# Depthwise convolution by 9 dense products over four interleaved time phases instead of 31 diagonal ones

## Chip, cores and metric

One Trainium2 chip, all 8 cores, one program on each. The metric is the device time in microseconds of the slowest core; lower is better. The median of three runs of the kernel before is 2750.61 us (2748.38 to 2758.83).

## The reference

One inference step of a decoder trunk of two layers over four prompts of 4096 tokens and 128 sample tokens, 1024 features. Layer 0 mixes by dilated attention, layer 1 by a convolution module; each is followed by a SwiGLU FFN. The convolution module is what matters here:

```python
def conformer_conv(h, w_pw1, b_pw1, w_dw, b_dw, ln_g, ln_b, w_pw2, b_pw2, buf):
    a, gate = jnp.split(h @ w_pw1 + b_pw1, 2, axis=-1)
    u = a * jax.nn.sigmoid(gate)
    ext = jnp.concatenate([prefix, u], axis=1)          # prefix: 30 rows of state or zeros
    z = depthwise_conv(ext, w_dw, width=31) + b_dw      # each channel by itself, along time
    z = jax.nn.silu(layer_norm(z, ln_g, ln_b))          # over the 1024 channels
    return z @ w_pw2 + b_pw2, ext[:, -30:]
```

## The kernel before

Each core owns half a prompt (2048 tokens), 32 tokens ahead of them as a halo, and 16 sample tokens. Everything is held transposed: channels on partitions in 8 chunks c of 128, tokens along the free dimension in 4 pieces p of 512 and a tail "T" (32 halo and 16 sample columns). `late_order()` writes out one list of steps, `LATE`, and each engine's program walks that list and does its part of every step, so the list fixes the order on each engine; semaphores (`Steps`) carry the dependences. PSUM banks are handed out in turn by `Banks` (here numbers 0 to 4 or fewer) and `fill` makes TensorE wait until a bank's last content is drained.

The convolution stage of layer 1 consists of these steps. `p1` (c, p), L921: 16 matmuls, value `pa` and gate `pg`; ScalarE takes the sigmoid into `gsb` (L1262), VectorE makes the glu and writes `uT` (L1595). `p1T`, L931, is the same for the tail, with `glu_tail` at L1603 and L1604. `sconv` is the convolution of the sample tokens on VectorE (`prodb` L1610, `tsm` L1613, `zs_f` L1615). All of `p1` comes first; then `z` (p, c), L942: for each of the 31 taps one matmul with a 128x128 diagonal matrix as weights over `uT` shifted by the tap. These matrices, `dg`, are built by GpSimd, one chunk at a time, as ident times the taps (L1829), in two buffers; a build waits for the conv two before it. VectorE evacuates z with its bias into `zf` (L1621), ScalarE makes `zb` and its square `zq` (L1278, L1279), and `ls` (L955, L957) sums both over the channels by a matmul with ones. `lst` turns sums into mean and reciprocal deviation (L1628 to L1632, ScalarE L1290 and L1292), `ln` subtracts and multiplies (L1636, L1640) and ScalarE's silu writes `zs` (L1296). `p2` (p, f), L975, is the second pointwise product; VectorE adds it to the residual `xr` (L1659) and ScalarE squares that (L1205) for the next norm, whose sums are `sum` (L854). The norm itself is `rstd` (ScalarE L1220, L1222), `mul` (VectorE, L1559) and `aff` (ScalarE, L1236). `bias` adds the second bias to `xr` on ScalarE (L1286). The stage ends with the first `gu`, gate and up of the FFN (L874). Before it stands `dn`, the down product of layer 0 (L897).

GpSimd's queue issues the weight loads (L1793, L1794 for the FFN, L1797 and L1798 for pw1, L1842 for pw2) in a written order between its builds; SP's queue loads constants and states and stores outputs (`vout` L1892, `convsT` L1923).

## Time and profile before

| | |
|---|---|
| median of the runs | 2750.61 us |
| profiled execution, time | 2737.51 us |
| its span, slowest core (6) | 2735.3 us |
| spans of the 8 cores | 2712.7 to 2735.3 us |
| mean granted TensorE clock | 0.950 to 0.958 |
| busy in the span: TensorE, VectorE, ScalarE, GpSimd | 2430.9, 989.0, 997.5, 405.3 us |

The profile is of one execution on its slowest core. Start times in it are microseconds from the span's start. A matmul's duration holds its way through the array, so back-to-back matmuls overlap; what one costs in a stream is the distance from start to start. Line numbers (L942) are those of the kernel before.

### The profile page before, as it was taken

The numbers are of one execution on the slowest core, as the hardware profiler recorded it, in microseconds if no ns is written. First come the engines' busy times: TensorE is split into PE (matmuls) and PEld (weight loads), VectorE is DVE, ScalarE is ACT, GpSimd is POOL, SyncE is SP. The second block draws the span as 40 slices with busy tenths as digits, with TensorE's granted clock in tenths as the row PEclk, the third lists the DMA queues.
The fourth block names the chain that finished last, engine by engine and source line by source line (L and its number), as shares of the span: only waits on it lengthen the run. The fifth ranks groups of instructions, "written<-read, shape, count | busy, mean of one in ns | idle before, by whom it ended". The sixth has DMA issues, their size and how long they took to land.

```text
span 2735.3 us, 52336 instructions; the slowest of 8 cores (2712.7 to 2735.3 us)
## 1 busy us (share of the span) xinstructions
PE 2430.9 (89%) x19746; PEld 1379.8 (50%) x19746; DVE 989.0 (36%) x1552; ACT 997.5 (36%) x2041; POOL 405.3 (15%) x420
## 2 busy tenths in 40 slices
PE   1489998799999999388999999997969879999997
PEld 0157776577767777234444444443424324444443
DVE  1634353335555455353311221343161342212222
ACT  2654644254554645145312231422342342212211
POOL 0000111111111111122101110133323101000100
PEclk7699999899999999599999999999989999999998
DMA  8446576664444443755545563772000025554643
GB/s 171 153 97 107 100 124 106 103 108 76 74 93 75 86 84 59 184 70 67 72 74 75 74 84 54 81 104 44 1 1 1 1 36 75 81 82 75 101 89 98
DMA packets 270482, 221.54 MB, mean 81 GB/s; under 512 B 49440, under 2 KB 240544, under 8 KB 269216
## 3 DMA queue, kind: packets, MB, share of 16 engines
q0 software_dynamic: 213312, 151.05, 40.2%
q1 hardware_dynamic: 56928, 67.14, 7.8%
q8 instruction: 166, 2.72, 0.4%
q14 instruction: 76, 0.62, 0.1%
HBM read 336.16 MB, written 33.02 MB: 135 GB/s over the span
## 4 chain that ended last, share of the span: by engine, by line
PE 79%; DMA 8%; DVE 6%; issue 3%; ACT 2%; POOL 1%; DVEq 0%; SPq 0%; ACTq 0%; POOLq 0%
PE ps_b L874 22%; PE ps_b L897 11%; PE ps_b L686 10%; PE ps_b L660 8%; PE ps_b L942 7%; PE ps_b L646 6%; DMA Kx<-ck 5%; PE ps_b L921 3%; PE ps_b L732 1%; PE ps_b L708 1%; PE ps_b L736 1%; PE ps_b L975 1%; PE ps_b L629 1%; DVE sq L1376 1%; DMA wst<-w_mod 1%
## 5 line engine op out<-in xcount | busy, mean ns | idle before, releaser
L874 PE MATMUL ps_b<-hF,wg 128*128 128x512 bf16 x1408 | 335.7, 381 | 10.0 <-ACT rstd L1220 6.8
L874 PE MATMUL ps_b<-hF,wu 128*128 128x512 bf16 x1408 | 333.7, 380 | 0.0
L897 PE MATMUL ps_b<-aT,wd 128*128 128x512 bf16 x1408 | 308.7, 379 | 0.0
L686 PE MATMUL ps_b<-wq,hT 128*128 128x128 bf16 x4736 | 306.0, 224 | 0.0
L686 PEld LDWEIGHTS ps_b<-wq,hT 128*128 128x128 bf16 x4736 | 292.8, 125 | 0.7
L1579 DVE TENSOR_TENSOR aT<-gsb,ps_b 128x512 bf16<-128x512 f32 x176 | 121.0, 688 | 463.6 <-PE ps_b L874 415.2
L660 PE MATMUL ps_b<-hT,wq 128*128 128x512 bf16 (+1 forms) x1216 | 285.1, 379 | 0.0
L1250 ACT ACTIVATE gsb<-ps_b 128x512 f32<-128x512 f32 x176 | 105.1, 597 | 356.9 <-PE ps_b L874 356.7
L1427 DVE TENSOR_TENSOR Pb<-Pf,Eb 128x512 bf16<-128x512 f32 x192 | 132.8, 692 | 271.0 <-ACT Pf L1126 265.9
L942 PE MATMUL ps_b<-uT,dg 128*128 128x512 bf16 x992 | 221.4, 383 | 4.5 <-DVE uT L1714 4.5
L874 PEld LDWEIGHTS ps_b<-hF,wu 128*128 128x128 bf16 x1408 | 138.1, 98 | 167.5 <-issue 2.4
L897 PEld LDWEIGHTS ps_b<-aT,wd 128*128 128x128 bf16 x1408 | 136.5, 98 | 162.4
L874 PEld LDWEIGHTS ps_b<-hF,wg 128*128 128x128 bf16 x1408 | 133.7, 98 | 164.4 <-issue 14.0
L1205 ACT ACTIVATE sqr<-xr 128x512 bf16<-128x512 f32 x128 | 80.4, 629 | 367.4 <-DVE xr L1535 333.6
L646 PE MATMUL ps_b<-hT,wq 128*128 128x512 bf16 (+1 forms) x960 | 190.7, 342 | 2.9 <-ACT hT L1067 2.9
L1762 POOL DMA_DIRECT2D Vx<-ck x96 | 68.3, 711 | 765.4 <-PE ps_b L781 573.9
L1535 DVE SCALAR_TENSOR_TENSOR xr<-ps_b,modT,xr 128x512 f32<-128x512 f32 x96 | 71.9, 750 | 293.3 <-PE ps_b L897 274.5
L1126 ACT ACTIVATE Pf<-ps_b 128x512 f32<-128x512 f32 (+2 forms) x216 | 121.0, 560 | 147.4 <-PE ps_b L708 129.9
L660 PEld LDWEIGHTS ps_b<-hT,wq 128*128 128x128 bf16 x1216 | 116.5, 99 | 113.3 <-issue 10.0
L942 PEld LDWEIGHTS ps_b<-uT,dg 128*128 128x128 bf16 x992 | 96.9, 98 | 125.0 <-issue 9.5
L1829 POOL TENSOR_TENSOR dg<-ident,wdw_sb 128x3968 bf16<-128x3968 bf16 x16 | 109.2, 6828 | 184.8 <-PE ps_b L942 184.8
L1446 DVE TENSOR_TENSOR acc<-ps_b,acc 128x512 f32<-128x512 f32 x128 | 113.3, 885 | 52.7 <-PE ps_b L736 51.7
(197 smaller groups left out, 2928.6 us busy)
## 6 DMA issues: line engine op xcount, KB each, us to landing
wst<-w_mod POOLq DMA_DIRECT2D x24, 1024.0 KB, 16.8
wg<-w_gate POOLq DMA_DIRECT2D x44, 512.0 KB, 7.0
wu<-w_up POOLq DMA_DIRECT2D x44, 512.0 KB, 9.2
wd<-w_down POOLq DMA_DIRECT2D x32, 704.0 KB, 6.5
wq<-wqkv POOLq DMA_DIRECT2D x24, 768.0 KB, 8.0
xstage<-xT SPq DMA_DIRECT2D x8, 2048.0 KB, 8.3
Kx<-ck POOLq DMA_DIRECT2D x96, 128.0 KB, 4.2
Vx<-ck POOLq DMA_DIRECT2D x96, 128.0 KB, 3.7
```

Of the source, the lines that this page charges most:

```text
L646: ins = pe.matmul(ps[:, :n], wq[b][:, k, 0:128], hT[:, k, t0:t0 + n], start=(k == 0), stop=(k == KC - 1))
L660: ins = pe.matmul(ps[:, :n], wq[b][:, k, 128:256], hT[:, k, t0:t0 + n], start=(k == 0), stop=(k == KC - 1))
L686: ins = pe.matmul(ps[:, qi * 128:(qi + 1) * 128], hT[:, k, tlo:tlo + 127 * r + 1:r], wq[b][:, k, 256:384], start=(k == 0), stop=(k == KC - 1))
L874: ins = pe.matmul(ps[:], wt[:, k, j % 2 * 128:j % 2 * 128 + 128], hcols(hF, p)[:, k, :], start=(k == 0), stop=(k == KC - 1))
L897: ins = pe.matmul(ps[:], wd[q % 2][:, j, :], aT[:, j, p % 2 * 512:p % 2 * 512 + 512], start=(j == 0), stop=(j == NJ - 1))
L942: ins = pe.matmul(ps[:], dg[i % 2][:, k, :], uT[:, c, 512 * p + 2 + k:512 * p + 514 + k], start=(k == 0), stop=(k == CW - 1))
L1126: act.activation(Pf[bi % 2][:, :cols], sc.of((u, j))[:, :cols], AF.Exp).then_inc(*sc.act.tick((u, j)))
L1250: act.activation(t[:], mm.of(key)[:], AF.Silu).then_inc(*mm.act.tick(key))
L1427: dve.tensor_tensor(pb[:].rearrange("p (s e q) -> p s e q", s=2, e=2), pf[:].rearrange("p (s e q) -> p s e q", s=2, e=2), band, ALU.mult). ...
L1446: dve.tensor_tensor(tok, ps.rearrange("p two (s q) -> p two s q", s=2), tok, ALU.add).then_inc(*nd.dve.tick((u, j)))
L1579: dve.tensor_tensor(aT[:, j, p % 2 * 512:p % 2 * 512 + 512], gsb[GATE_I[step] % 2][:], mm.of(("up", l, j, p))[:], ALU.mult).then_inc(*mm.d ...
L1829: pool.tensor_tensor(dg[i % 2][:], ident[:].unsqueeze(1).broadcast_to([128, CW, 128]), wdw_sb[:, c, :].unsqueeze(2).broadcast_to([128, CW, ...
```

## The change

The convolution is written over four interleaved time phases s (token = 4t + s). A tile of 128 partitions then holds 32 channels times 4 phases instead of 128 channels, and a tap between any two phases is a full block of the weight matrix: 9 dense 128x128 products of 256 columns (one per shift of t) give 1024 tokens of 32 channels. There are 32 channel groups g and two halves h of 1024 tokens; a step `z` (h, j) does the two groups 2j and 2j + 1 in one PSUM bank.

- The glu now writes `uT` sorted by phase in a buffer of one block (c, h), two buffers; the last 8 columns of the first half are kept in `carry`. The flag that blanks the halo is applied in each `glu_tail`.
- SP moves each block from `uT` to `uP` by 16 DMAs of 32 partitions x 264 elements (`to_phases`), and the result of silu, `zfb`, back to `zsN` by 16 DMAs per quarter of a half (`from_phases`).
- Stages are interleaved: `conv_order` runs 16 blocks B (h = B // 8, c = B % 8), each with `p1` for two pieces and the convolution of an earlier block (one before in the first half, two in the second). `p2` of both halves comes after all convolutions.
- GpSimd builds 32 weight sets of 2304 elements instead of 16 of 3968, two per block, between the weight loads of pw1, which have buffers of their own (`wpa`, `wpg`). `wp2` is loaded in four parts after the last `p1`. The first two weight pairs of the FFN of layer 1 are loaded after the last conv instead of one during `p2`.
- The LayerNorm works on 256 columns x 2 groups; its sums use a matrix that adds over the 32 channels of a phase. `p2` and its residual see tokens by phase, so `xr` is read and written at a step of 4 elements.
- The tail's norm ahead of the stage moves into the last down step.

The diff, cut to its core:

```diff
+        out.append(("dn", l, 2 * h, f))
+        if (l, h, f) == (0, 1, KC - 1):
+            out += [("sumT", s), ("rstdT", s), ("normT", s)]
+        out.append(("dn", l, 2 * h + 1, f))
...
+def conv_order(left, side):
+    def convolve(h, c):
+        out = []
+        for j in (2 * c, 2 * c + 1):
+            out += [("z", h, j)] + [("ls", h, j - 1)] * (j > 0)
+        return out
+    order = []
+    n_side = -(-len(side) // 6)
+    bias = [("bias", p, f) for p in range(4) for f in range(KC)]
+    for B in range(16):
+        h, c = B // KC, B % KC
+        first, second, extra = [("p1", c, 2 * h)], [("p1", c, 2 * h + 1)], []
+        if B == 0:
+            second = left + second
+        extra += side[B * n_side:(B + 1) * n_side]
+        if 1 <= B <= KC:
+            extra += bias[2 * B - 2:2 * B]
+        elif B >= 12:
+            extra += bias[16 + 4 * (B - 12):20 + 4 * (B - 12)]
+        if B == KC:
+            second += [("lsT",), ("lnT",)]
+        if B == KC + 1:
+            second = [("ls", 0, 15), ("lst", 0)] + [("ln", 0, j) for j in range(2)] + second
+            second += [("ln", 0, j) for j in range(2, 6)]
+        elif B in (KC + 2, KC + 3):
+            extra += [("ln", 0, 6 + 5 * (B - KC - 2) + j) for j in range(5)]
+        if h == 0:
+            second += [("p1T", c), ("sconv", c)]
+        conv = convolve(0, B - 1) if 1 <= B <= KC else convolve(1, B - KC - 2) if B >= KC + 2 else []
+        order += first + spread(second + conv, extra)
+    order += convolve(1, KC - 2) + convolve(1, KC - 1)
+    for h in range(2):
+        pairs = [(p, f) for f in range(KC) for p in (2 * h, 2 * h + 1)]
+        steps, rest = lagged([("p2",) + x for x in pairs], [("sum", "f1") + x for x in pairs], 3)
+        if h == 0:
+            order += steps[:1] + [("ls", 1, 15), ("lst", 1)] + spread(steps[1:], [("ln", 1, j) for j in range(16)])
+            order += rest + [("rstd", "f1", 0), ("rstd", "f1", 1), ("p2T",)]
+        else:
+            order += steps[:1] + [("sumT", "f1"), ("rstdT", "f1")]
+            order += spread(steps[1:], norm_chunks("f1", 0)[1:] + norm_chunks("f1", 1)[1:])
+    return order, rest
...
-            def conv(p, c):
-                i = p // 2 * KC + c
-                if p == 0 and c == 0:
-                    pe.wait_ge(*mm.dve.at(("pa", KC - 1, 3)))
-                    pe.wait_ge(*smp_conv.at("flag"))
+            def conv(h, j):
+                i = h * 16 + j
+                if j % 2 == 0:
+                    pe.wait_ge(*fwd[j // 2 % 2].at(h * KC + j // 2))
                 pe.wait_ge(*dg_done.at(i))
-                ps = fill(("z", p, c))
-                for k in range(CW):
-                    ins = pe.matmul(ps[:], dg[i % 2][:, k, :], uT[:, c, 512 * p + 2 + k:512 * p + 514 + k], start=(k == 0), stop=(k == CW - 1))
-                ins.then_inc(*mm.full.tick(("z", p, c)))
...
+            def norm_sums(h, j):
+                i = ZB_I[(h, j)]
+                if j == 0:
+                    pe.wait_ge(*ln_read.at(("m1", 2 + h)))
+                for x, t, ready in ((0, zb[i % 2], zb_done), (256, zq, zq_done)):
+                    pe.wait_ge(*ready.at((h, j)))
+                    for g2 in range(2):
+                        ins = pe.matmul(psum[5 + h][:, x:x + 256], cw[:, 1184:1312], t[:, g2, :], start=(j == 0 and x == 0 and g2 == 0),
+                                        stop=(j == 15 and x == 256 and g2 == 1))
+                ins.then_inc(*ln_full.tick((h, j)))
...
             def pw2(p, f):
+                h, i = p // 2, p % 2
+                if p == 0 and f % 2 == 0:
+                    pe.wait_ge(*wp2_ld[f // 2].at(f // 2))
...
+                    if f == 0 and i == 0 and k % 2 == 0:
+                        pe.wait_ge(*bwd[k // 2].at((h, k // 2)))
+                    ins = pe.matmul(ps[:], wp2[:, f // 2, k, f % 2 * 128:f % 2 * 128 + 128], zsN[h][:, k, 2 * i:2 * i + 2, :], start=(k == 0),
+                                    stop=(k == KC - 1))
...
+                B = p // 2 * KC + c
+                u = uT[B % 2]
                 ba, g = vec[:, V_BPW1 + c:V_BPW1 + c + 1], gsb[GATE_I[step] % 2]
+                by_phase, g_by_phase = mm.of(key)[:].rearrange("p (t s) -> p s t", s=4), g[:].rearrange("p (t s) -> p s t", s=4)
...
+                if i == 0 and B >= 2:
+                    dve.wait_ge(*fwd[B % 2].at(B - 2))
+                if p == 1:
+                    dve.scalar_tensor_tensor(carry[:, c], by_phase[:, :, 120:128], ba, g_by_phase[:, :, 120:128], ALU.add, ALU.mult)
+                elif p == 2:
+                    dve.tensor_copy(u[:, :, 0:8], carry[:, c])
+                elif p == 3:
                     dve.scalar_tensor_tensor(convst[:, c, :], mm.of(key)[:, 482:], ba, g[:, 482:], ALU.add, ALU.mult)
-                dve.scalar_tensor_tensor(uT[:, c, 32 + p * 512:32 + (p + 1) * 512], mm.of(key)[:], ba, g[:], ALU.add,
+                dve.scalar_tensor_tensor(u[:, :, 8 + i * 128:136 + i * 128], by_phase, ba, g_by_phase, ALU.add,
                                          ALU.mult).then_inc(*mm.dve.tick(key))
             def glu_tail(step, c):
                 key = ("pT", c)
                 ba, g = vec[:, V_BPW1 + c:V_BPW1 + c + 1], gsb[GATE_I[step] % 2]
                 dve.wait_ge(*mm.act.at(key))
+                dve.tensor_scalar(gflag[:], g[:, 0:32], flg[:, 0:1], None, ALU.mult).then_inc(*smp_conv.tick(("flag", c)))
...
-                dve.scalar_tensor_tensor(uT[:, c, 0:32], mm.of(key)[:, 0:32], ba, g[:, 0:32], ALU.add, ALU.mult)
...
+                dve.wait_ge(*smp_conv.at(("flag", c)))
+                dve.scalar_tensor_tensor(uT[c % 2][:, :, 0:8], mm.of(key)[:, 0:32].rearrange("p (t s) -> p s t", s=4), ba,
+                                         gflag[:].rearrange("p (t s) -> p s t", s=4), ALU.add, ALU.mult).then_inc(*mm.dve.tick(key))
...
+            def conv_bias(h, j):
+                key = ("z", h, j)
                 dve.wait_ge(*mm.full.at(key))
-                dve.tensor_scalar(zf[p % 2][:, c, :], mm.of(key)[:], vec[:, V_BDW + c:V_BDW + c + 1], None, ALU.add).then_inc(*mm.dve.tick(key))
...
+                dve.tensor_tensor(zf[:, 2 * j:2 * j + 2, :], mm.of(key)[:].rearrange("p (g t) -> p g t", g=2),
+                                  vP[:, 0, 2 * j:2 * j + 2].unsqueeze(2).broadcast_to([128, 2, 256]), ALU.add).then_inc(*mm.dve.tick(key))
...
+            def normalize(h, j):
+                z = zf[:, 2 * j:2 * j + 2, :]
+                dve.tensor_tensor(z, z, mean[:].unsqueeze(1).broadcast_to([128, 2, 256]), ALU.subtract).then_inc(*ln_dve.tick((h, "sub", j)))
+                dve.wait_ge(*ln_dve.at((h, "sub", j)))
+                if j == 0:
+                    dve.wait_ge(*ln_act.at((h, "rstd")))
+                dve.tensor_tensor(z, z, rln[:].unsqueeze(1).broadcast_to([128, 2, 256]), ALU.mult).then_inc(*ln_dve.tick((h, j)))
...
+                x = xr[:, f, h * 1024:(h + 1) * 1024].rearrange("p (t s) -> p s t", s=4)[:, 2 * i:2 * i + 2, :]
                 dve.wait_ge(*mm.full.at(key))
-                dve.wait_ge(*bias_done.at((p, f)))
-                dve.scalar_tensor_tensor(x, mm.of(key)[:], modT[:, 1, 16 + f, 0:1], x, ALU.mult, ALU.add).then_inc(*mm.dve.tick(key))
...
+            def load_block(B):
+                c = PW1_BLOCKS[B][1]
+                if B >= 2:
+                    pool.wait_ge(*block_used(B - 2))
+                pool.dma_start(out=wpa[B % 2][:], in_=w_pw1[:, :, c * 128:(c + 1) * 128]).then_inc(*wpa_ld[B % 2].tick(B))
+                pool.dma_start(out=wpg[B % 2][:], in_=w_pw1[:, :, D + c * 128:D + (c + 1) * 128]).then_inc(*wpg_ld[B % 2].tick(B))
...
             def diagonals(i):
-                c = i % KC
+                j = i % 16
                 if i >= 2:
-                    pool.wait_ge(*mm.full.at(("z", (i - 2) // KC * 2 + 1, (i - 2) % KC)))
-                pool.tensor_tensor(dg[i % 2][:], ident[:].unsqueeze(1).broadcast_to([128, CW, 128]),
-                                   wdw_sb[:, c, :].unsqueeze(2).broadcast_to([128, CW, 128]), ALU.mult).then_inc(*dg_done.tick(i))
+                    pool.wait_ge(*mm.full.at(("z", (i - 2) // 16, (i - 2) % 16)))
+                pool.tensor_tensor(dg[i % 2][:].rearrange("p g m (s c) -> p (g m s) c", s=4),
+                                   cw[:, j * 72:(j + 1) * 72].unsqueeze(2).broadcast_to([128, 72, 32]),
+                                   cw[:, 1152:1184].unsqueeze(1).broadcast_to([128, 72, 32]), ALU.mult).then_inc(*dg_done.tick(i))
...
+            pool.wait_ge(*quad_used(21))
+            load_block(0)
+            pool.wait_ge(*down_used(14))
+            load_block(1)
+            pool.wait_ge(*down_used(15))
+            pool.dma_start(out=cw[:], in_=wphase).then_inc(*cw_ld.tick("cw"))
+            pool.wait_ge(*cw_ld.at("cw"))
             diagonals(0)
             diagonals(1)
-            pool.wait_ge(*mm.full.at(("pT", KC - 1)))
-            for i in range(2):
-                pool.dma_start(out=wp2[i][:], in_=w_pw2[:, :, i * 512:(i + 1) * 512]).then_inc(*wp2_ld.tick(i))
-            for i in range(2, 2 * KC):
-                diagonals(i)
-            pool.wait_ge(*mm.full.at(("p2", 3, 3)))
+            for B in range(15):
+                if B + 2 < 16:
+                    load_block(B + 2)
+                if B == 14:
+                    pool.wait_ge(*block_used(15))
+                    for i in range(4):
+                        pool.dma_start(out=wp2[:, i, :, :], in_=w_pw2[:, :, i * 256:(i + 1) * 256]).then_inc(*wp2_ld[i].tick(i))
+                diagonals(2 * B + 2)
+                diagonals(2 * B + 3)
+            pool.wait_ge(*mm.full.at(("z", 1, 15)))
             load_quad(QUAD_I[("f", 1, 0, 0)])
+            load_quad(QUAD_I[("f", 1, 0, 1)])
...
+            def to_phases(B):
+                h, c = PW1_BLOCKS[B]
+                if h == 0:
+                    sp.wait_ge(*mm.dve.at(("pT", c)))
+                else:
+                    sp.wait_ge(*mm.dve.at(("pa", c, 3)))
+                    sp.wait_ge(*mm.full.at(("z", 0, 2 * c + 1)))
+                for q in range(4):
+                    for s in range(4):
+                        sp.dma_start(out=uP[s * 32:s * 32 + 32, 4 * c + q, :],
+                                     in_=uT[B % 2][q * 32:q * 32 + 32, s, :]).then_inc(*fwd[B % 2].tick(B if q == s == 3 else (B, q, s)))
+            def from_phases(h, i):
+                sp.wait_ge(*silu_done.at((h, 4 * i + 3)))
+                for q in range(4):
+                    for s in range(4):
+                        sp.dma_start(out=zsN[h][q * 32:q * 32 + 32, 2 * i:2 * i + 2, s, :],
+                                     in_=zfb[s * 32:s * 32 + 32, 8 * i + q:8 * i + q + 5:4, 0:256]).then_inc(
+                            *bwd[i].tick((h, i) if q == s == 3 else (h, i, q, s)))
             for step in LATE:
-                if step[0] == "y" and step[2] % 2 == 1:
+                if step[0] == "p1T":
+                    c = step[1]
+                    to_phases(c)
+                    sp.dma_start(out=convsT[c], in_=ext[c % 2][:]).then_inc(*ext_st[c % 2].tick(c))
...
+                elif step[0] == "p1" and step[2] == 3:
+                    to_phases(KC + step[1])
...
+                elif step[0] == "ln" and step[2] % 4 == 3:
+                    from_phases(step[1], step[2] // 4)
+                elif step[0] == "y" and step[2] % 2 == 1:
```

## Rows read from the trace of the kernel before

**Rows 1.** The page's first part: busy us (share of the span) x instructions.

```profile
PE 2430.9 (89%) x19746; PEld 1379.8 (50%) x19746; DVE 989.0 (36%) x1552; ACT 997.5 (36%) x2041; POOL 405.3 (15%) x420
```

**Rows 2.** The page's second part: tenths in 40 equal slices.

```profile
PE   1489998799999999388999999997969879999997
PEclk7699999899999999599999999999989999999998
DMA  8446576664444443755545563772000025554643
```

**Rows 3.** Window: us; busy PE, PEld, DVE, ACT, POOL (count); PEclk, DMA share, GB/s.

```profile
1729.00:2235.00 506.00, 427.07 (x2084) 189.13 (x2082) 192.84 (x268) 185.88 (x285) 139.03 (x50) 0.94 0.23 30
```

**Rows 4.** Timeline of TensorE: start, us, group; in brackets idle time before it.

```profile
1729.36 1.89 PE L921 MATMUL ps_b<-hF,wg 128*128 128x512 bf16 x8
1731.09 1.89 PE L921 MATMUL ps_b<-hF,wu 128*128 128x512 bf16 x8
1855.10 3.57 PE L921 MATMUL ps_b<-hF,wg 128*128 128x512 bf16 x8 [10.91 <-DVE uT L1595]
2007.30 0.59 PE L955 MATMUL ps_b<-zb,ones_b 128*128 128x512 bf16 x1 [13.82 <-ACT zb L1278]
2235.48 3.57 PE L874 MATMUL ps_b<-hF,wg 128*128 128x512 bf16 x8 [6.78 <-ACT rstd L1220]
```

**Rows 5.** TensorE by line and shape: busy us, mean ns, idle before.

```profile
L942 PE MATMUL ps_b<-uT,dg 128*128 128x512 bf16 x992 | 221.4, 383 | 4.5 <-DVE uT L1714 4.5
L660 PE MATMUL ps_b<-hT,wq 128*128 128x256 bf16 x64 | 8.3, 272 | 0.0
```

**Rows 6.** Timeline of VectorE and GpSimd around three builds.

```profile
1838.26 14.59 DVE L1610 TENSOR_TENSOR prodb<-ext,wdw_sb 128x496 f32<-128x496 f32 x1
1838.69 13.61 POOL L1829 TENSOR_TENSOR dg<-ident,wdw_sb 128x3968 bf16<-128x3968 bf16 x2
1987.48 5.95 DVE L1630 TENSOR_TENSOR rln<-mean 128x512 f32<-128x512 f32 x1
1993.54 0.69 DVE L1632 SCALAR_TENSOR_TENSOR rln<-ps_b,rln 128x512 f32<-128x512 f32 x1
1994.14 6.51 DVE L1636 TENSOR_TENSOR zf<-zf,mean 128x512 f32<-128x512 f32 x1
1993.20 6.91 POOL L1829 TENSOR_TENSOR dg<-ident,wdw_sb 128x3968 bf16<-128x3968 bf16 x1 [0.32 <-PE ps_b L942]
```

**Rows 7.** DMA issues: KB each and us to landing; GpSimd's issue; SP issuing vout.

```profile
wu<-w_pw POOLq DMA_DIRECT2D x16, 256.0 KB, 5.9
vout<-vst SPq DMA_DIRECT2D x168, 64.0 KB, 1.9
1744.52 0.88 POOL L1797 DMA_DIRECT2D wg<-w_pw  x1 [5.29 <-PE ps_b L921]
395.95 1.06 SPq L1892 DMA_DIRECT2D vout<-vst  x2
395.57 1.44 SPq L1892 DMA_DIRECT2D vout<-vst  x3
396.68 0.82 SPq L1892 DMA_DIRECT2D vout<-vst  x2
```

**Rows 8.** VectorE and ScalarE by line, in the stage; the strided accumulate.

```profile
L1595 DVE SCALAR_TENSOR_TENSOR uT<-ps_b,vec,gsb 128x512 bf16<-128x512 f32 x32 | 24.0, 749 | 45.1 <-ACT gsb L1262 43.6 <-PE ps_b L921 1.2 <-DVE zs_f L1615 0.2
L1640 DVE TENSOR_TENSOR zf<-zf,rln 128x512 f32<-128x512 f32 x32 | 22.2, 692 | 4.5 <-ACT rln L1292 1.0 <-DVE zf L1636 0.5
L1594 DVE SCALAR_TENSOR_TENSOR convst<-ps_b,vec,gsb 128x30 f32<-128x30 f32 x8 | 2.0, 248 | 19.0 <-ACT gsb L1262 19.0
L1610 DVE TENSOR_TENSOR prodb<-ext,wdw_sb x8: 674/676/14585, 1795.9 to 1866.2; 128x496 f32<-128x496 f32 x8
339.35 1.08 DVE L1446 TENSOR_TENSOR acc<-ps_b,acc 128x512 f32<-128x512 f32 x1 [0.29 <-PE ps_b L736]
L1262 ACT ACT_TABLE_LOAD x4 | 5.1, 1283 | 3.9 <-PE ps_b L921 3.8
```

315 lines of the change are left out of this document (139 added, 176 removed).

## The prediction

> **What bounds the kernel now.** I read five views in this order. The page's busy shares say that TensorE is busy 2430.9 of 2735.3 us [rows 1], so any work taken from it counts unless something else takes its place. The slices say where that is not so: near three quarters of the span the PE digit falls to 6 and 7 and the clock digits stay high, while the DMA digits fall to 0 to 2 [rows 2]. That is the convolution stage, and it has DMA engines to spare. The stage runs from the first pw1 matmul at 1729.36 to the first gate matmul of layer 1 at 2235.48 [rows 4]: 506 us. In it TensorE is busy 427 us, VectorE 193, ScalarE 186 and GpSimd 139 [rows 3].
>
> Priced at full clock the stage is shorter still. Eight 128x512 matmuls take 1.73 us from start to start, 0.216 us each [rows 4], which at 512 columns is the 2.4 GHz level. By counts, conv's with its row [rows 5], the others from the loops: pw1 512 x 0.216 = 110.6; its tail 8 x 0.41 = 3.3; conv 992 x 0.216 = 214.5; LayerNorm sums 64 x 0.216 = 13.8; pw2 256 x 0.216 = 55.3; square sums and small tails 10. Sum 407. So 99 us of the 506 are waits and matmuls at a lower clock, the two longest, 10.9 and 13.8 us, and the slow matmuls behind them are in the timeline [rows 4]. The 10.9 us one matters most for this change. There prodb, an operation of VectorE over two SBUF tiles, lasted 14.59 us instead of 0.67, exactly while GpSimd built two sets of diagonals (13.61 us). Later mean*mean lasted 5.95 and z-mean 6.51 us, each until a GpSimd operation ended, while an operation with a PSUM operand between them took 0.69 [rows 6]. So VectorE's SBUF-only operations stand still while GpSimd's tensor_tensor runs, and behind them everything else on VectorE.
>
> **TensorE.** Removed: 992 matmuls of 512 columns. Added: 2 halves x 32 channel groups x 9 = 576 of 256 columns. Price of one: below, half of 0.216 = 0.108; above, the 64 such matmuls of the K projection, 8.3 us / 64 = 0.129 [rows 5], which holds a tail per group of eight. Without those tails, (8.3/8 - 0.27)/7 = 0.110. I take 0.113: 65 us, bounds 62 and 74. The Trainium skill (TensorE: Matmul & The Clock Gate, Back-to-back issue gap) gives 262 cycles for 256 columns, 0.109 us: an estimate of 63 us by that page. LayerNorm sums become 128 of 256 columns, 14.5 us. Pw1, pw2 and the rest stay. TensorE's own floor for the stage: 110.6 + 3.3 + 65 + 14.5 + 55.3 + 10 = 259 us.
>
> **GpSimd.** 16 products of 3968 elements at 6.83 us (109 us) [rows 6] become 32 of 2304. By elements 6.82 x 2304/3968 = 3.96 us, 127 us in all; the other bound is 6.82 as today. I take 3.96, since the operation is long against any fixed part. A block then has 2 x 3.96 + two weight issues of 0.88 [rows 7] = 9.7 us of GpSimd. The order is what binds: in a block TensorE does pw1 (32 x 0.216 = 6.9), its tail (0.4), conv of the block before (36 x 0.113 = 4.1) and sums (0.9) = 12.3 us. The first conv product ends 2 us before the block does and releases one build, the second another; behind both stand the loads for the block after next. Counted from the block's end: -2 + 7.9 + 0.9 + 5.9 to landing [rows 7] = 12.7 us, against 12.3 at which TensorE wants them. A first small stall.
>
> **VectorE.** A block of the first half costs it two glu (0.75 each as now; the nearest operation with a 16-byte stride in f32, an accumulate of the same 512 elements, takes 1.08 against 0.69 for a dense multiply, so up to 1.1), the carry 0.25, the tail's small operations 0.7, the sample conv 1.9 with its waits, two evacuations of the same size as a glu 1.5, on average two norm multiplies 1.4 [rows 8]: 7.3 to 8 us. That fits in 12.3, but prodb, the flag product and the multiplies are SBUF-only and can each be caught by one or two builds, 4 to 8 us. Five PSUM banks let TensorE run on some 5 us. I take 14 us for blocks 2 to 7, between 12.7 and 7.6 + 7.9 + 0.4 = 16, and 13 for block 8. Blocks 9 to 11 hold the 32 normalize operations of the first half (32 x 0.69 = 22 us), statistics with ScalarE's chain (5), six glu and four evacuations (9), and 8 us of builds per block that they cannot pass. ScalarE also swaps between sigmoid and silu there at 1.28 us a table load [rows 8]. TensorE needs 31 us for these three blocks, the VectorE sum is near 58, and part of it drains into the later blocks: I take 46. Blocks 12 to 15 have nothing SBUF-only, 13 each.
>
> **The relayout.** 16 DMAs of 17 KB per block from SP. vout's issues are the nearest: each is 0.33 us, and of four in a row the second starts 0.38, the third 1.11 and the fourth 1.60 us after the first, 0.53 apart (0.38 to 0.73), landing 1.9 us after issue [rows 7]. That is 8.5 + 1.9 = 10.4 us (8 to 13.6). It starts about 1.3 us after the pw1 tail and is wanted by the next block's conv, one period after that tail: 12.3 - 1.3 - 10.4 leaves 0.6 us of cover, and 2.3 at the 14 us that I take for the block. Hidden, but barely; at 0.73 it costs 1 to 2 us a block. Block 1 has nothing in front: conv 0 starts at 7.7 + 1.3 + 10.4 = 19.4 and block 1 ends near 24.
>
> The Trainium skill (DMA: Bandwidth & Descriptors, Rules for kernel authors) warns that many transfers under 64 KB pay mostly overhead, and its Anatomy section puts a fixed 2.0 us on each. If that were paid one after another it would be an estimate of 33 us a block instead of 10.4. The rows show issue at 0.53 with landings overlapping, so I price it as a rival below, from rows.
>
> **After the last pw1.** Its end, X, frees wp2's place. TensorE has conv 10 to 15 left, 13.6 us of work. GpSimd has four builds left and four wp2 issues (3.6) in the middle: 2.2 + 7.9 + 3.7 + 7.9 = 21.7, then the last product: X + 24.7 with its sums. Then 16 pw2 groups of the first half (27.6 + sums) during which VectorE must do the statistics, 16 residuals with a strided x (0.75 + 0.4 = 1.15) and 32 x 0.69: 7.5 + 18.4 + 22 = 48 us, and only then the last 16 DMAs go: 48.5 + 10.4 = 59 us until the second half's pw2 can end its first group. Its cover, pw2 of the first half, is 10 or more us too short even after PSUM banks slow it. The second half: 27.6 + 3.4 + 2 at lower clock = 33.
>
> **Sum.** To the end of block 1 24; blocks 2 to 7 84; block 8 13; 9 to 11 46; 12 to 15 52: 219. End of conv 219 - 4.9 + 24.7 = 239. Pw2: 59 + 33. Stage 331 us against 506: 175 us less. Edits priced at nothing: the tail's norm of layer 1 moves between two down groups, covered by 22 matmuls, 4.75 us, against a chain of about 2 us; without the cover 2 us. Layer 1's first weights are loaded earlier, and norm of pieces 0 and 1 is done before the gate; both are in the stage's end. Bias adds sit on ScalarE, which has idle time in blocks 1 to 8. The profiled execution took 2737.5 us around a span of 2735.3, 13 us below the median of 2750.6; the stage's change applies alike: 2737.5 - 175 = 2562.5 there and 2575 us as a median.
>
> **Rivals.**
> (a) TensorE stays the bound: VectorE's SBUF-only operations mostly miss the builds, as 7 of 8 prodb did, at 0.67 us each but for the one of 14.59 [rows 8]. Then the floor 259 + 7 in block 1 + 11 at the pw2 turn = 277, saving 229: 2521 us. Against it: two builds, 7.9 us, would fill 65% of each block.
> (b) Shared access binds throughout: every block costs VectorE's 7.6 to 9 plus two builds, 16.9 us. 7.7 + 15 x 16.9 + 8 more in 9 to 11, then 20 + 92 = 381; saving 125: 2626 us. For it: the 14.59 row. If builds cost nearer 6.82, GpSimd alone gives 15.4 a block, about the same time.
> (c) The other side: the DMAs go one after another. At 1.9 us each, 16 take 30 us, 15 blocks 456, plus 7.7 + 20 + 92 + 20 for the last group: 596, that is 90 us slower, 2840 us. It turns slower than before from (506 - 120)/15 = 25.7 us a block, 1.6 us per DMA. Against it: 0.53 apart.
> (d) The change does not do what it says, that is conv's matmuls cost per instruction and not per column: 576 x 0.216 = 124, 59 us more than taken, most of it in blocks that stall already: about 2620 us. Against it: 0.129 at most for 256 columns.
>
> **Chances.** Forecast 0.55, (a) 0.17, (b) 0.20, (c) 0.04, (d) and the rest 0.04. The range reaches to (a) on one side and, past (b), to 2640 for dearer builds. A measurement of this kernel tells about 0.5% (14 us) from no change. Faster by more than that: forecast, (a), (b), (d) = 0.95; within 0.01; slower 0.04.
>
> **What would show it.** Conv's matmul group at 576, start to start 0.108 to 0.13. GpSimd's build near 3.96 us. SBUF-only VectorE operations (multiply, z-mean, prodb) with single durations of 4 to 8 us in blocks 1 to 11, and TensorE's waits there released by VectorE evacuations or by a weight load. Block period 12.5 to 14 in 12 to 15. Conv 12 to 15 each waiting for a build; one TensorE wait near 10 us for the relayout before the second half's pw2. SP issues 0.4 to 0.6 us apart. I am wrong if conv waits for uP in every block (c), if the builds keep 6.8 us, or if the stage's waits sum far from 331 - 259 = 72 us.

## The result, and the profile after

The changed kernel takes 2709.3 us (median of 4 runs, 2706.5 to 2711.3) where the kernel before takes 2750.6 in the same session: ratio 0.984, 95% interval [0.981, 0.987]. It is faster, as forecast, but by 1.6% and not by the 6.4% that the forecast's 2575 us meant; the time lies far outside the range of 2520 to 2640. In some executions of any of these kernels the cores of one die run at a lower clock and take longer; the times and ratios here leave them out.

The page of the changed kernel, its slowest core 0: busy us, then three lines of tenths in 40 slices. They answer to [rows 1, 2].

```profile
PE 2285.7 (84%) x19182; PEld 1350.1 (50%) x19394; DVE 1030.7 (38%) x1569; ACT 1007.0 (37%) x2074; POOL 432.3 (16%) x439
PE   1489998789999999388999999865645689999997
PEclk7689999999999999689999999977878899999998
DMA  8546576764453444844646454533242615454643
```

TensorE gave up 145 us of work, 2430.9 to 2285.7, and only 29 us of span went with it. Its digits in the stage, which were 9 to 6, are now 8 6 5 6 4 5 6 8, and the clock digits, nearly all 9 before, are mostly 7 and 8. So the work left, and idle time and a lower clock took its place. Line numbers from here on are those of the kernel whose rows are shown. The stage as one window (us; busy PE, PEld, DVE, ACT, POOL; PEclk, DMA share, GB/s), against [rows 3]:

```profile
1736.15:2207.72 471.57, 294.01 (x1699) 158.92 (x1719) 230.75 (x279) 187.19 (x306) 165.78 (x69) 0.81 0.34 53
```

471.6 us against 506.1, and 470.4 to 474.5 on the eight cores. What TensorE waited for in it (in total, times, longest):

```profile
PE ps_b L982 <- ACT zb L1305: 70.1, 9, 9.8
PE ps_b L951 <- DMA wpg<-w_pw: 45.0, 5, 12.5
PE ps_b L971 <- DMA uP<-uT: 16.4, 2, 11.2
PE ps_b L1003 <- DMA zsN<-zfb: 14.2, 2, 9.3
PE ps_b L884 <- ACT sqr L1230: 11.5, 7, 4.0
PE ps_b L971 <- DVE uT L1640: 6.2, 3, 5.4
PE ps_b L951 <- DVE uT L1640: 5.2, 2, 4.6
PE ps_b L971 <- POOL dg L1881: 3.0, 2, 1.6
```

With four small rows these are 176 us. TensorE was busy 294 us where the forecast's floor at full clock is 259; I put the 35 us between them down to the low clock. Together that is some 212 us over the floor, where the forecast had 72: the 141 us in question. Two rows, 115 us, hold most of it: TensorE at the norm sums (L982) and at the pw1 weights (L951).

**The norm sums, first half.** All engines around one block of the first half (start, us, group; idle time and its releaser in brackets), selected rows:

```profile
1827.33 8.49 POOL L1881 TENSOR_TENSOR dg<-cw 128x2304 bf16<-128x2304 bf16 x2 [13.38 <-PE ps_b L971]
1827.45 2.13 PE L971 MATMUL ps_b<-uP,dg 128*128 128x256 bf16 x18
1827.50 4.42 DVE L1593 TENSOR_TENSOR tmp<-xr,rstd 128x512 f32<-128x512 f32 x1
1831.85 4.51 DVE L1658 TENSOR_TENSOR prodb<-ext,wdw_sb 128x496 f32<-128x496 f32 x1
1837.76 0.69 DVE L1676 TENSOR_TENSOR zf<-ps_b,vP 128x512 f32<-128x512 f32 x1 [0.17 <-DVE zs_f L1663]
1838.60 0.63 ACT L1305 ACTIVATE zb<-zf 128x512 bf16<-128x512 f32 x1 [11.36 <-DVE zf L1676]
1839.38 0.59 PE L982 MATMUL ps_b<-zb,cw 128*128 128x256 bf16 x2 [9.79 <-ACT zb L1305]
```

Read it from the top. The first conv product of the block ends at 1827.3 and frees the first of the two builds; the second product, over at 1829.6, frees the second, so that the two run back to back until 1835.8. VectorE's next two operations, a norm multiply (0.69 us when alone) and prodb (0.67), touch SBUF only; they last 4.42 and 4.51 us, each until a build ends. The evacuation of that same conv product, 0.69 us, stands behind them and the rest of the sample convolution, zb behind the evacuation, and the norm sums behind zb. TensorE's order has these sums right behind the second product, so it stands there from 1829.6 for 9.79 us. The Trainium skill (SBUF — State Buffer, Who interferes with whom) states an exclusive pair of ports that GpSimd holds for a whole instruction and that a VectorE operation with two SBUF inputs needs; these rows agree, 4.42 and 4.51 us. An operation with a PSUM input took 0.69 us under a build (2010.42 in the next rows).

**The pw1 weights, second half.** The same view in block 12:

```profile
2010.40 8.04 POOL L1881 TENSOR_TENSOR dg<-cw 128x2304 bf16<-128x2304 bf16 x2 [15.84 <-PE ps_b L971]
2010.42 0.69 DVE L1676 TENSOR_TENSOR zf<-ps_b,vP 128x512 f32<-128x512 f32 x1
2018.39 0.94 POOL L1849 DMA_DIRECT2D wpa<-w_pw  x1
2019.33 0.88 POOL L1850 DMA_DIRECT2D wpg<-w_pw  x1
2025.35 3.19 PE L951 MATMUL ps_b<-hF,wpa 128*128 128x512 bf16 x7 [12.25 <-DMA wpg<-w_pw]
```

In this half conv runs two blocks behind. The builds in front of the loads are freed by the conv product at the end of the block, and the loads behind them are for the very next block, no longer for the one after it. So 8.04 + 0.94 + 0.88 us and the landing all lie between two blocks: 12.25 to 12.45 us three times, before blocks 13, 14 and 15, and 6.58 before block 12.

### The profile page after: what moved, and what is told of

The parts are those of the page before. It is cut to its first block, busy times and chain, and to the rows that moved or that the text cites. A ratio compares the mean times of both kernels' runs of the same rounds, so it can differ in the third digit from the quotient of the medians.

```text
span 2706.5 us, 51971 instructions; the slowest of 8 cores (2688.0 to 2706.5 us)
## 1 busy us (share of the span) xinstructions
PE 2285.7 (84%) x19182; PEld 1350.1 (50%) x19394; DVE 1030.7 (38%) x1569; ACT 1007.0 (37%) x2074; POOL 432.3 (16%) x439
## 4 chain that ended last, share of the span: by engine, by line
PE 70%; DMA 10%; DVE 6%; issue 6%; ACT 4%; SPq 3%; POOL 2%; DVEq 0%; ACTq 0%; POOLq 0%
PE ps_b L904 21%; PE ps_b L927 11%; PE ps_b L719 10%; PE ps_b L693 7%; PE ps_b L679 5%; DMA Kx<-ck 5%; PE ps_b L951 4%; SPq L1998 2%; PE ps_b L765 1%; PE ps_b L741 1%; PE ps_b L769 1%; SPq L1990 1%; DVE prodb L1658 1%; POOL dg L1881 1%; PE ps_b L662 1%
## 5 line engine op out<-in xcount | busy, mean ns | idle before, releaser
L904 PE MATMUL ps_b<-hF,wg 128*128 128x512 bf16 x1371 | 330.0, 380 | 7.4 <-DMA wu<-w_up 3.2
L719 PEld LDWEIGHTS ps_b<-wq,hT 128*128 128x128 bf16 x4736 | 294.0, 126 | 0.6
L693 PE MATMUL ps_b<-hT,wq 128*128 128x512 bf16 (+1 forms) x1180 | 277.4, 377 | 2.7 <-ACT QT L1113 0.8
L679 PE MATMUL ps_b<-hT,wq 128*128 128x512 bf16 (+1 forms) x919 | 184.0, 340 | 5.3 <-ACT QT L1113 3.0
L1569 DVE SCALAR_TENSOR_TENSOR xr<-ps_b,modT,xr 128x512 f32<-128x512 f32 x96 | 71.9, 750 | 289.5 <-PE ps_b L927 270.5
L1881 POOL TENSOR_TENSOR dg<-cw 128x2304 bf16<-128x2304 bf16 x32 | 133.4, 4185 | 209.4 <-PE ps_b L971 204.6
L1442 DVE CAST KT<-ps_b 128x512 bf16<-128x512 f32 (+1 forms) x152 | 102.2, 674 | 68.6 <-PE ps_b L693 67.6
L1842 POOL DMA_DIRECT2D wg<-w_gate x44 | 38.8, 882 | 556.6 <-PE ps_b L904 283.8
```

The lines of the kernel that those rows point to most:

```text
L679: ins = pe.matmul(ps[:, :n], wq[b][:, k, 0:128], hT[:, k, t0:t0 + n], start=(k == 0), stop=(k == KC - 1))
L693: ins = pe.matmul(ps[:, :n], wq[b][:, k, 128:256], hT[:, k, t0:t0 + n], start=(k == 0), stop=(k == KC - 1))
L719: ins = pe.matmul(ps[:, qi * 128:(qi + 1) * 128], hT[:, k, tlo:tlo + 127 * r + 1:r], wq[b][:, k, 256:384], start=(k == 0), stop=(k == KC - 1))
L904: ins = pe.matmul(ps[:], wt[:, k, j % 2 * 128:j % 2 * 128 + 128], hcols(hF, p)[:, k, :], start=(k == 0), stop=(k == KC - 1))
L1881: pool.tensor_tensor(dg[i % 2][:].rearrange("p g m (s c) -> p (g m s) c", s=4), cw[:, j * 72:(j + 1) * 72].unsqueeze(2).broadcast_to([128, ...
```

## The experiments

The stage is given on core 0 from its first pw1 matmul to the first gate matmul of layer 1 (471.6 us in the changed kernel); every ratio is to the kernel before, and the changed kernel's is 0.984. Waits of TensorE are given on the slowest core of a run unless core 0 is named. The edits are shown shortened.

**1. Builds of 32 elements.**

```diff
-  pool.tensor_tensor(dg[...] 128 x 2304, ...)
+  if i >= 2: pool.tensor_tensor(dg[i % 2][:, 0, 0, 0:32], ...)
```

> From the third of the 32 builds on, GpSimd writes 32 elements per partition instead of 2304, so conv multiplies by stale diagonals (the values of conv are left wrong, the count and shape of all TensorE, VectorE, ScalarE work and of all DMAs stays). My theory: TensorE's 70 us of waits at the norm sums in the first half and the 45 us at the pw1 weights in the second both hang on the builds, and most of the low clock with them. Then the time falls by 115 us of waits and some 20 to 30 us of clock, to 2565 to 2600 us. Rival A, the sixteen relayout DMAs per block or VectorE's own sum are the limit: above 2680 us. Rival B, the clock stays low whatever the waits: near 2595 to 2620 us with a granted clock in the stage still near 0.8.

Measured: 2649 us, ratio 0.966 [0.960, 0.971]; stage 405.0, 66.6 us less. That is less gain than the theory or rival B had, and more than rival A. The waits, from the chip's slowest core:

```profile
PE ps_b L982 <- ACT zb L1305: 27.4, 9, 10.9
PE ps_b L951 <- DMA wpg<-w_pw: 25.6, 4, 7.1
PE ps_b L971 <- DMA uP<-uT: 19.6, 2, 10.8
```

The length of the builds explains some 67 of the 141 us in this order. Part of each of the two waits is there even without it: the loads still come 6.9 us late because they are freed late, and the sums still cost 1.6 to 2.1 us a block by their place alone. My theory had put all of both on the builds' length.

**2. Loads ahead of the builds.**

```diff
+  load_block(2)
   for B in range(15):
-      if B + 2 < 16: load_block(B + 2)
+      if B + 3 < 16: load_block(B + 3)
       diagonals(2 * B + 2); diagonals(2 * B + 3)
```

> GpSimd issues the loads of each pw1 block ahead of the two builds that stood in front of them, one block earlier; nothing else is changed. My theory: in the second half conv runs two blocks behind, so the builds were released in the same moment as the loads were wanted; with the loads first the 45 us of waits for the pw1 weights go, 4 of 12.3 us each in blocks 12 to 15 among them, and the time falls by 40 to 60 us (clock with it), to 2650 to 2670 us. Rival, the shared access to SBUF limits the second half: the waits only change their name (conv waits for a build, or the norm sums for VectorE), and the time stays at 2695 or more.

Measured: 2678 us, ratio 0.976 [0.972, 0.979]; stage 437.4, 34 us less, but only 24 less on cores 1 and 2. No wait for the pw1 weights is left of the 45 us, and builds run as before. So that wait was order. Its gain was 24 us by the ratios, short of the 40 to 60 expected; on core 0 the wait for the relayout grew from 16.4 to 27.5 us and the one at the sums from 70.1 to 75.7. The rival, at 2695 or more, falls.

**3. VectorE's order.**

```diff
-  second += [("p1T", c), ("sconv", c)]          # multiplies spread behind
+  first += [("sconv", B - 1)] + multiplies      # ahead of the second glu
```

> In blocks 1 to 7 VectorE's sample convolution (of the block before) and the norm multiplies are put directly behind the first glu of the block, ahead of the second, so that the evacuations of conv follow the conv products with nothing between; the builds are as they were. My theory: the 8 to 10 us that TensorE waits at the norm sums in each of these blocks are VectorE operations on SBUF alone standing still under two builds; in the new place the builds are almost over, so 50 to 70 us go: 2640 to 2665 us. Rival, builds take the shared access for 8.5 of every 12 us, so the same operations are caught wherever they stand and block the glu and the banks instead: 2695 us or more.

Measured: 2691 us, ratio 0.980 [0.977, 0.984]; stage 452.8, 19 us less; the waits at the sums went from 70.1 to 42.4 us. A miss by 25 us. The timeline says what remained: in the new order prodb lasts 0.67 us again, but the norm multiplies behind it still meet the first build (5.14 us for two), and the next small SBUF-only operation, the flag product of 32 elements in the glu's tail, meets the second.

```profile
1806.52 5.14 DVE L1598 TENSOR_TENSOR tmp<-xr,rstd 128x512 f32<-128x512 f32 x2 [0.41 <-ACT hF L1268]
1806.72 8.86 POOL L1886 TENSOR_TENSOR dg<-cw 128x2304 bf16<-128x2304 bf16 x2 [13.16 <-PE ps_b L976]
1812.78 2.83 DVE L1652 TENSOR_SCALAR gflag<-gsb,flg 128x32 f32<-128x32 f32 x1
1815.52 0.94 POOL L1854 DMA_DIRECT2D wpa<-w_pw  x1
1815.89 1.28 DVE L1681 TENSOR_TENSOR zf<-ps_b,vP 128x512 f32<-128x512 f32 x2
```

**4. Both, and the flag product on ScalarE.**

```diff
-  dve.tensor_scalar(gflag[:], g[:, 0:32], flg[:, 0:1], None, ALU.mult)
+  act.activation(gflag[:], t[:, 0:32], AF.Copy, scale=flg[:, 0:1])   # + edits 2, 3
```

> Loads first and VectorE's new order together, and the flag product (32 elements, the operation that was still caught for 2.8 us by a build in the profile of the new order alone) moved from VectorE to ScalarE. Theory: the parts add, 28 us for the loads (stage 471.6 to 443.8), 19 for the order (to 452.8), and the caught flag product gives back another 2.8 us and its follow-up in each of blocks 3 to 7, some 15 us, and the relayout then starts earlier too: 60 us off the changed kernel, 2640 to 2655 us. Rival, the builds' capacity: the sum comes out well below its parts, 2670 us or more.

Measured: 2649 us, ratio 0.966 [0.964, 0.968]; stage 409.9, 62 us less. The parts add (34 + 19, and 9 left for the flag product, which is no more than the cores' stages differ by in this run), and with the true builds the kernel is as fast as with builds of 32 elements in the old order. That speaks against a limit set by what the builds take from the shared access; run 8 decides it.

**5. The norm sums later.**

```diff
-  z(j), ls(j-1), z(j+1), ls(j), p1, p1
+  z(j), z(j+1), p1, ls(j), p1, ls(j+1)
```

> Only TensorE's norm sums move (with ScalarE's waits for them): the sums of a block's two conv products stand behind the next block's first and second pw1 groups, not behind the next conv product. VectorE's order and the builds are unchanged. My theory: TensorE stands at the sums for 8 to 10 us per block only because they come right behind the conv product; moved 3.5 us later they take 3.5 us or more off each of 9 waits, and the wait that is left stands at the same line: minus 25 to 45 us, 2665 to 2685 us. Rival, the PSUM banks hold TensorE next: the wait reappears at the fill of the pw1 groups with its full length and the time stays at 2700 or more.

Measured: about 2700 us, ratio 0.984 [0.979, 0.988]; stage 454.3, 17 us less in the trace, not to be told in the time. On core 0 the wait at the sums fell from 70.1 to 23.4 us, but the one for the pw1 weights rose from 45.0 to 68.2: half of the gain went into the next late thing. The time is the rival's, but what TensorE waited for next was the weights and not a PSUM bank.

**6. The relayout as one DMA.**

```diff
-  for q, s in 4 x 4: sp.dma_start(out=uP[s*32:.., 4*c+q, :], in_=uT[B%2][q*32:.., s, :])
+  sp.dma_start(out=uP[:, 4*c:4*c+4, :], in_=uT[B % 2][:])
```

> The relayout of a block is one DMA with the same bytes (128 partitions x 1056 elements, no change of partitions, so conv's input and the output are wrong) in place of sixteen of 32 partitions; the way back stays as it was. Theory: the sixteen issues, 10 us, are hidden but for the wait in block 1 (11.2 us) and the second one (5.2 us): conv of block 0 starts some 9 us earlier, minus 10 to 16 us, 2693 to 2700 us. Rival, SP's issues or their landings hold the blocks all along: minus 40 us or more, below 2670 us.

Measured: 2703 us, ratio 0.986 [0.984, 0.987], stage 474.4: nothing, neither the forecast 10 to 16 us nor more. Here the relayout is hidden behind the waits for the norm sums and the weights. Conv starts 5 us earlier and stands longer later (builds 8.1 us against 3.0, weights 49.8 against 45.0).

**7. The full order.** Edits 2, 3, 4 and 5, and the normalize steps of the first half, which were packed into blocks 9 to 11, over blocks 9 to 14.

```diff
+  LN = {10: (7, 8), 11: (9, 10), 12: (11, 12), 13: (13, 14), 14: (15,)}   # 0 to 6 in block 9
```

> Loads first, VectorE's order and the flag product on ScalarE as in the run before; besides the norm sums stand behind the next block's pw1 groups, and the sixteen normalize steps of the first half, packed into blocks 9 to 11 before, are spread over blocks 9 to 14, seven of them in block 9, in which no build runs but at its beginning. Theory: the 1.6 to 2.1 us that TensorE waited at the sums in every block even with tiny builds go (some 25 us in 14 blocks), and so does the longest wait of block 10 (10.9 us with tiny builds): 2590 to 2620 us. Rival, VectorE and ScalarE are too full in blocks 9 to 15 (two more changes of ScalarE's table per block): no better than the run before, 2640 us or more.

Measured: 2643 us, ratio 0.964 [0.961, 0.966]; stage 405.6. Only 4 us better in the stage than run 4, which is the rival's number, and only in part for the rival's reason. The waits of its slowest core:

```profile
PE ps_b L982 <- DMA uP<-uT: 36.4, 8, 7.7
PE ps_b L962 <- DVE uT L1655: 27.6, 10, 6.0
PE ps_b L982 <- DVE uT L1655: 14.4, 1, 14.4
PE ps_b L1014 <- DMA zsN<-zfb: 13.9, 2, 9.3
PE ps_b L993 <- ACT zb L1320: 8.4, 2, 5.0
```

The sums' 42 us are 8.4 now. The relayout has come up in their place with 36.4 us, and beside it stand 42 us of waits for a PSUM bank that VectorE's glu holds, which are the rival's.

**8. The full order with builds of 32 elements.** Edits 1 and 7 together.

> The kernel with the full new order, and builds of 32 elements per partition instead of 2304 from the third on (conv's values are wrong). It says what the builds still cost once nothing stands behind them. Theory, the builds cost by where they stand: under 15 us less than the full order with true builds. Rival, they cost by what they take from the shared access: 30 us or more less.

Measured: ratio 0.962 [0.958, 0.967] against 0.964 with the true builds, not to be told apart; stage 393.1 against 405.6. So the same builds cost 67 us of the stage in the old order and 12.5 in this one. On the eight cores the stage is 389.4 to 394.6 us here and 403.6 to 410.7 in run 7. As the theory had it: they cost by what stands next to them.

**9. Conv one block later everywhere**, and the loads of the second half one block earlier still.

```diff
-  z = [(0, B - 1)] if 1 <= B <= KC else [(1, B - KC - 2)] if B >= KC + 2 else []
+  z = [(0, B - 2)] if 2 <= B <= KC + 1 else [(1, B - KC - 3)] if B >= KC + 3 else []
```

> The full order, and conv one block later everywhere: two blocks behind pw1 in the first half, three in the second; the pw1 loads of the second half are issued one block earlier still. Conv of block 0 is then wanted after block 2. In the full order conv waited for the relayout eight times, 36.4 us in all, in every second block 6 to 7.7 us, and twice for VectorE, 14.4 us the longest. Theory: 10.4 us of relayout has 0.6 to 2.3 us of cover and loses it as soon as VectorE is late, so a block more of cover takes out nearly all of these waits and their clock: minus 30 to 45 us against the full order, 2600 to 2612 us. Rival: VectorE and ScalarE, which also make TensorE wait for a bank 27.6 us, are the bound by then and the time stays within 10 us of the full order, 2633 us or more.

Measured: 2625 us, ratio 0.957 [0.955, 0.959]; stage 393.6. This is the fastest version that computes the reference, 4.3% under the kernel before and 2.8% under the changed one. On core 0 the wait for the relayout fell from 37.1 to 3.1 us, as the theory said; the waits of pw1 for a PSUM bank that VectorE holds rose from 28.0 to 38.8, so that 17 us came (12 in the stage) and not 30 to 45.

**10. The full order with one relayout DMA.** Edits 6 and 7 together.

> The full order with the relayout of a block as one DMA in place of sixteen (conv's input and the output are wrong). In the changed kernel this alone was worth nothing that could be told (0.9856 against 0.9842 of the kernel before). Theory: there the relayout was hidden behind the waits for the norm sums; with those gone it is the bound, so that here it is worth its 36 us of waits: 2600 to 2615 us. Rival: hidden here too, 2635 us or more.

Measured: 2611 us, ratio 0.952 [0.950, 0.954]; stage 377.5, 28 us under the full order. The edit that was worth nothing in the changed kernel is worth 31 us here, and the forecast holds. Sixteen DMAs a block are dear, but only once nothing slower stands in front.

**11. Filler for the idle time.** 30 matmuls ahead of six waits at the sums, 50 ahead of four for the weights.

```diff
+  for i in range(n): pe.matmul(psum[7][:], cw[:, 1184:1312], hF[h][:, 0, 0:512], start=True, stop=True)
```

> The changed kernel, with idle TensorE time filled: in six places of the first half 30 matmuls of 512 columns (6.5 us) into a PSUM bank that nothing uses then, ahead of the norm sums for which TensorE waits 8 to 10 us, and in four places of the second half 50 (10.8 us) ahead of the pw1 weights for which it waits 12.3 us. Their results are read by nobody. The trace of the changed kernel has 35 us of low clock in the stage (PE busy 294 for 259 of work at full clock). Theory: the lower granted clock follows the waits, so 80 us of useless work cost nothing and give back 15 to 25 us: 2685 to 2695 us. Rival A, the clock falls for a reason that idle time does not set: unchanged, 2705 to 2712. Rival B, the added work delays what it should only fill: 2715 us or more.

Measured: 2708 to 2724 us, ratio 0.990 [0.985, 0.995]; stage 472.0. PEclk rose from 0.81 to 0.90 and the time did not fall. By blocks (first pw1 to first pw1): the first block with 50 of them took 32.3 us against 26.0, because the wait there is only 6.6 us; the next three took 23.6 against 25.3 to 26.7. In the first half the sums still waited 1.6 to 3.3 us behind the filler, and in most of these blocks the first matmuls after that still ran at the lower clock (0.92 to 0.94 over the block, 0.78 to 0.80 without the filler); the six blocks together are 3 us shorter. The placing leaves the question open.

**12. The multiplies in blocks 0 and 1**, four normalize steps in block 10 and three in each of 11 to 14, on top of run 9.

```diff
-  n_side = -(-len(side) // 6)
+  n_side = -(-len(side) // 2)
```

> The kernel with conv one block later, with two more moves: the sixteen norm multiplies go to blocks 0 and 1, before the builds of the loop begin (in the profile of the run before, one of them lasted 5.15 us under a build and TensorE then waited 11.2 and 4.5 us for a bank), and only four normalize steps stay in block 10, the others go three at a time behind the first glu of blocks 11 to 14, where TensorE waited 9.4 us. Theory: what is left of VectorE's waits, 50 us, is again operations on SBUF alone at the wrong time; minus 10 to 25 us, 2600 to 2616 us. Rival: they come from VectorE's and ScalarE's full order in these blocks; 2620 us or more.

Measured: 2631 to 2651 us, ratio 0.962 [0.954, 0.970]; stage 400.0 against 393.6. No gain; the rival's number. On core 4, where run 9 had 38.4 us of waits of pw1 for a bank and 8.4 at the sums, they are 40.8 and 16.8 now. The last 50 us of VectorE's waits are not cured by moving the same operations again.

**13. The filler only in blocks 13 to 15.** The same 50 matmuls.

> The changed kernel with 50 useless matmuls of 512 columns (10.8 us) only in blocks 13, 14 and 15, in each of which TensorE waits 12.3 us for the pw1 weights. The first filler run put such a load also where the wait was shorter; there the block grew by 6.7 us, and in blocks 13 to 15 it fell from 26.0 to 23.6 us. Theory: the low clock behind a long wait costs 2.4 us per block here, so these blocks take 23.6 us and the stage 7 us less; 2702 to 2705 us, hardly to be told from 2709 in the time but plain in the trace. Rival: the granted clock stays low behind the wait, or the time comes back at the end of the stage: the stage keeps its 471 us.

Measured: ratio 0.985 [0.980, 0.990], which tells nothing in the time, as expected. In the trace the stage is 463.5 to 466.1 us on six of the cores, 7 less; on cores 2 and 3 it is 478 and 481. One window of core 0 and one of core 2, over the same blocks:

```profile
1996.00:2030.00 34.00, 31.03 (x165) 16.12 (x167) 4.83 (x8) 6.78 (x11) 9.82 (x4) 1.00 0.39 48
2018.00:2050.00 32.00, 32.00 (x146) 15.61 (x145) 3.87 (x6) 7.18 (x12) 14.50 (x7) 0.81 0.25 36
```

On core 0 the clock with the filler is 1.00 and blocks 13 and 14 take 23.9 and 23.8 us, against 26.7 and 25.3. On core 2 TensorE is busy without a gap and yet has a clock of 0.81 throughout, 0.263 us from start to start for 512 columns where full clock (2.4 GHz) gives 0.216. The Trainium skill (TensorE: Matmul & The Clock Gate, Seeing it yourself) describes a peak-current limit that takes a whole die to 13/16 when three of its cores run dense matmuls. 13/16 is 0.81, as on core 2. That the whole die fell does not fit: core 3 has this spacing in its pw1 groups from 1983 to 2070, while cores 0 and 1 of the same die have it in none of theirs from 1900 to 2240, unless their starts lie over 80 us apart. Nor is the filler shown to be the reason, since cores 2 and 3 have the spacing already at 1926 and 1914, before the first of it. So the low clock behind a 12.3 us wait costs 2.3 us a block, and keeping TensorE busy does not always buy it back. The theory stands for six cores, and why two differ stays open.

## Why the prediction was wrong

The stage by its own steps, core 0, from the starts of the pw1 groups (first block 1736.15, block 2 1770.34, block 8 1909.25, block 9 1928.90, block 12 1999.70, end of the last pw1 2086.2, first pw2 2111.70, gate 2207.72):

| step | forecast | measured |
|---|---|---|
| to the end of block 1 | 24 | 34.2 |
| blocks 2 to 7 | 84 | 138.9 |
| block 8 | 13 | 19.6 |
| blocks 9 to 11 | 46 | 70.8 |
| 12 to the last pw1 | 47.1 | 86.5 |
| to the end of conv | 24.7 | 25.5 |
| both pw2 | 92 | 96.0 |
| stage | 331 | 471.6 |

Three groups of rows carry the terms that held. The groups of conv and of the builds, and two more of VectorE (busy us, mean ns of one | idle before):

```profile
L971 PE MATMUL ps_b<-uP,dg 128*128 128x256 bf16 x576 | 75.5, 290 | 25.7 <-DMA uP<-uT 16.4 <-DVE uT L1640 6.2 <-POOL dg L1881 3.0
L1881 POOL TENSOR_TENSOR dg<-cw 128x2304 bf16<-128x2304 bf16 x32 | 133.4, 4185 | 209.4 <-PE ps_b L971 204.6 <-DMA cw<-wphase 4.8
L1640 DVE SCALAR_TENSOR_TENSOR uT<-ps_b,vec,gsb 128x512 bf16<-128x512 f32 x32 | 35.9, 1121 | 43.5 <-ACT gsb L1289 38.8 <-PE ps_b L951 4.7
L1712 DVE SCALAR_TENSOR_TENSOR xr<-ps_b,modT,xr 128x512 f32<-128x512 f32 x31 | 35.5, 1147 | 21.4 <-PE ps_b L1003 21.3
```

- **TensorE's prices held.** 18 conv matmuls take 1.97 us from start to start of what follows (2.13 with the last one's way through the array), 0.109 each at full clock, where 0.113 was taken from [rows 4, 5]. That speaks against rival (d). The Trainium skill (TensorE: Matmul & The Clock Gate, Back-to-back issue gap) gives 262 cycles for 256 columns, which at 2.4 GHz is the same 0.109. The group's 75.5 us are above 65 by the low clock and by overlaps.
- **The build held**: 4.04 us undisturbed, 4.19 in the mean, against 3.96 worked out from [rows 6].
- **VectorE's strided operations** came out at their upper bound: the glu 1.12 us (bound 1.1, 0.75 expected), the residual 1.147 (1.15 taken). The glu adds 32 x 0.37 = 12 us to VectorE, spread over 16 blocks.
- **The relayout's chain**: issues 0.63 us apart (10.01 us for sixteen) against 0.53 [rows 7], landing 1.8 against 1.9. "Hidden, but barely" held in the changed kernel (run 6) only because blocks became 23 us long; run 10 shows the price once the blocks are shorter, 28 to 31 us, which the forecast had at nothing. Before the second half's pw2 two waits, 5.0 and 9.3 us, stand where one near 10 was named; pw2 as a whole was 4 us longer.
- **Failed: the block of 14 us, by "Five PSUM banks let TensorE run on some 5 us".** The catch of SBUF-only operations was foreseen, with its length [rows 6]. What was not read is who waits for VectorE. The bank count was taken as TensorE's slack, but the norm sums stand in TensorE's order one product behind the conv product whose evacuation was late, so the slack was about 2 us and a catch by two builds cost 8 to 10 us in each block. Blocks 2 to 7 took 55 us more than forecast, and 52.9 us of waits at the sums stand in them. Of the 7 us in block 8 only 1.6 is such a wait; 2.6 is one at the tail's sums, and TensorE itself was busy 15.2 us there instead of 12.3. Runs 3, 4 and 5 move one side or the other of this dependence and take the wait down.
- **Failed: "against 12.3 at which TensorE wants them. A first small stall."** The sum of 12.7 us was right for both halves, but the time at which the loads are wanted was taken from the first half. In the second, conv is two blocks behind and the builds are freed one block later, and the loads with them: 12.3 us of wait instead of 0.4, three times, and 6.6 once just before block 12. The three, 37 us, are most of the 39 us in blocks 12 to 15; run 2 takes it out by order alone.
- **Failed in the other direction too: "Conv 12 to 15 each waiting for a build"** and 46 us for blocks 9 to 11. Builds made conv wait 3.0 us in all. Blocks 9 to 11 waited for other things: 9.56 us at the first sums of block 10, where VectorE may not overwrite zf until the sixteen DMAs of the way back have landed, 5.4 and 4.6 us for VectorE, 6.0 at the next sums and 1.2 and 6.6 for weights. The wait for the way back had no term at all. The normalize operations mostly missed the builds (788 and 807 ns in the mean), which the forecast had standing still.
- **Block 1**: forecast 19.4 us to the first conv product, measured 27.3. The relayout has 10.01 + 1.8 us where 10.4 were taken; its first issue came 7.5 us after block 0's pw1 groups, where 1.3 were given to VectorE and ScalarE. Two norm multiplies that met the first two builds, 1.61 and 2.92 us, stand in this stretch.
- **The low clock**: a granted clock of 0.81 instead of 0.94, some 35 us, where the sum has 2 us of it. Behind a wait of 12.3 us it costs 2.3 us (run 13). But it hardly leaves with the waits: run 9 has 72 us fewer waits on core 0, and TensorE's busy time falls only from 294.0 to 289.5 us. The stage of run 9:

```profile
1725.24:2118.84 393.60, 289.52 (x1700) 158.84 (x1720) 198.79 (x271) 196.53 (x319) 163.41 (x69) 0.87 0.41 64
```

As for the rivals: (b), the shared access in every block, came nearest with 381 us and pointed the right way, but its mechanism is not what ran. With the same builds and the same operations the stage is 393.6 us in run 9 and 471.6 here. (c) is refuted for the way in (two waits in the stage).

What stays open: of the 141 us, orders account for 78 (run 9). Run 9 leaves 104 us of waits and some 30 us of low clock. Half of the waits are where VectorE is late (38.4 and 12.1 us on core 4); whether that is VectorE's and ScalarE's load or yet another dependence was not settled, nor what keeps the clock down when most of the long waits are gone. A relayout in fewer DMAs that keeps the values was not tried.

## What to carry to other kernels

Slack is not the number of free buffers: for each operation that may be late, walk the consumer engine's own order and find the first instruction that needs it. When a loop runs with another lag in its second half, work out every "wanted by" again for it, since a queue that was ahead by a block may now be behind by one. And where a stage has several limits close together, an edit's worth depends on what else is there: one DMA for sixteen was worth 0 us in the changed kernel and 31 in the reordered one.
